# Reordering the first RMS norm of a two-block fp32 transformer kernel, and splitting its small input transfers over three semaphores

### Which function is being tuned?

```
def rmsnorm(x, g):
    y = x * rsqrt(mean(x * x, axis=-1, keepdims=True) + EPS)
    return y * g

xn = rmsnorm(x, ln_mix_g)
z = xn @ w_in + b_in                 # q, k, v, pool, two gates
... sliding-window attention, pooling, gated merge, w_o
... PEER layer (top-k over product keys, 16384 experts), final norm
... second block: dilated attention, spatial gating, gated feed-forward
```

### What was edited?

The four tiles' squares and reciprocals are issued without waiting for transposed tiles: the gain of a tile comes two tiles later on VectorE, and so does the high part on ScalarE. The first three weight items, one of which was split between tiles, are split after all four tiles on both engines. The transposes wait for the tables only (now the first small transfer), the gains for the columns only, the negated sinks for the third transfer. The order of GpSimd's norm work stays the same.

```diff
             def turn_norm(norm, tile):
                 s = norm.normed[tile % 2]
                 pe.wait_ge(*at("normed", norm.tag, tile))
-                pe.wait_ge(*at("small_in"))
+                pe.wait_ge(*at("tables_in"))
...
-            for step in turns(4, TILES, 1):
-                for k, tile in step:
-                    if k == 2:
-                        turn_norm(mix_norm, tile)
+            for tile in range(TILES):
+                turn_norm(mix_norm, tile)
...
-            A.dma_start(columns[:, :], t["columns"]).then_inc(*up("small_in", by=16))
-            A.dma_start(tables[:, :], t["tables"]).then_inc(*up("small_in", by=16))
+            A.dma_start(tables[:, :], t["tables"]).then_inc(*up("tables_in", "tables_in", by=16))
+            A.dma_start(columns[:, :], t["columns"]).then_inc(*up("columns_in", "columns_in", by=16))
             A.dma_start(v_sink_rows[:, :], t["rows"][0:1, 0:144].to_broadcast([P, 144])).then_inc(
-                *up("small_in", "small_in", by=16))
-
-            for step, now_ in enumerate(turns(4, TILES, 1)):
-                for k, tile in now_:
-                    if k == 1:
-                        norm_scale(mix_norm, tile)
-                    if k == 3:
-                        norm_high(mix_norm, tile)
-                if step == 4:
-                    split_next()
-            split_next()
-            split_next()
+                *up("sinks_in", "sinks_in", by=16))
+
+            for tile in range(TILES):
+                norm_scale(mix_norm, tile)
+                if tile >= 2:
+                    norm_high(mix_norm, tile - 2)
+            norm_high(mix_norm, TILES - 2)
+            norm_high(mix_norm, TILES - 1)
+            for _ in range(LEAD):
+                split_next()
...
-            for step, now_ in enumerate(turns(4, TILES, 1)):
-                for k, tile in now_:
-                    if k == 0:
-                        norm_square(mix_norm, tile)
-                    if k == 1:
-                        norm_inverse(mix_norm, tile)
-                    if k == 2:
-                        dve.wait_ge(*at("small_in"))
-                        norm_gain(mix_norm, tile)
-                if step == 4:
-                    split_next()
-            split_next()
-            split_next()
-            dve.wait_ge(*at("small_in"))
+            for tile in range(TILES):
+                norm_square(mix_norm, tile)
+                norm_inverse(mix_norm, tile)
+                if tile >= 2:
+                    dve.wait_ge(*at("columns_in"))
+                    norm_gain(mix_norm, tile - 2)
+            norm_gain(mix_norm, TILES - 2)
+            norm_gain(mix_norm, TILES - 1)
+            for _ in range(LEAD):
+                split_next()
+            dve.wait_ge(*at("sinks_in"))
             V.tensor_scalar(neg_sinks[:, :], sink_row, -1.0, None, ALU.mult).then_inc(*up("neg_sinks", "neg_sinks"))
...
-            for step, now_ in enumerate(turns(4, TILES, 1)):
-                for k, tile in now_:
-                    if k == 3:
-                        norm_low(mix_norm, tile)
-                if step == 4:
-                    split_next()
-            split_next()
-            split_next()
+            for tile in range(TILES):
+                norm_low(mix_norm, tile)
+            for _ in range(LEAD):
+                split_next()
```

### What does the profiler show before the change?

One profiled execution on the slowest core, in us unless ns is written; L12 is line 12 of the kernel. 1 busy time (PEld: TensorE's weight loads), 2 busy tenths in 40 slices (PEclk: granted clock), 3 DMA queues, 4 the chain that ended last, 5 costly groups with the idle time before them and its releaser, 6 DMA issues.

```text
span 2389.9 us, 27222 instructions
## 1 busy us (share of the span) xinstructions
PE 2238.9 (94%) x11009; PEld 1921.3 (80%) x11009; DVE 1501.9 (63%) x2323; ACT 986.9 (41%) x1434; POOL 606.6 (25%) x337
## 2 busy tenths in 40 slices
PE   6999998999899999989999999999899777999998
PEld 4756887889899988978888988888678556888887
DVE  3574345799998988847767777877841734332233
ACT  3453333333348988833333333323333434222322
POOL 1000002335453444414524434444110012000000
PEclk9999999999999999999999999999999768999999
DMA  4101233226358989987888878999422102222222
GB/s 148 54 18 66 98 123 114 72 89 211 115 177 286 346 338 343 344 298 287 324 292 313 322 290 332 370 357 346 180 80 88 36 14 75 98 96 98 97 96 80
DMA packets 127549, 448.63 MB, mean 188 GB/s; under 512 B 9408, under 2 KB 58688, under 8 KB 98752
## 3 DMA queue, kind: packets, MB, share of 16 engines
q1 hardware_dynamic: 31536, 225.46, 26.5%
q0 software_dynamic: 36864, 134.23, 15.5%
q10 hardware_dynamic: 59024, 87.20, 10.2%
HBM read 403.86 MB, written 42.99 MB: 187 GB/s over the span
## 4 chain that ended last, share of the span: by engine, by line
PE 64%; DVE 21%; ACT 9%; DMA 3%; issue 2%; ACTq 0%; POOL 0%; DVEq 0%
PE bank L432 20%; PE bank L434 20%; PE bank L433 20%; ACT hot_w L1163 3%; ACT staged L1178 2%; DVE low L1437 2%; ACT high L924 2%; DVE hot L1786 1%; DMA row_xt_low<-in_u_experts,row_i 1%; DMA raw<-in_v_experts 1%; PE bank L842 1%; DVE top_i L1649 1%; PE bank L584 1%; DVE key_score L1651 1%; DVE top_i L1655 1%
## 5 line engine op out<-in xcount | busy, mean ns | idle before, releaser
L1437 DVE TENSOR_TENSOR low<-raw,high 128x2048 fp32r<-128x2048 f32 x183 | 419.5, 2297 | 540.0 <-ACT high L924 538.6
L432 PE MATMUL bank<-xt_high,high 128*128 128x384 f32 (+1 forms) x1736 | 639.0, 368 | 28.3 <-ACT hidden L1118 11.7
L433 PE MATMUL bank<-xt_low,high 128*128 128x384 f32 (+1 forms) x1736 | 624.9, 360 | 0.0
L434 PE MATMUL bank<-xt_high,low 128*128 128x384 f32 (+1 forms) x1736 | 624.5, 360 | 0.0
L924 ACT ACTIVATE high<-raw 128x2048 fp32r<-128x2048 f32 x211 | 402.7, 1912 | 271.0 <-DMA raw<-in_weights 142.8
L432 PEld LDWEIGHTS bank<-xt_high,high 128*128 128x128 f32 x1736 | 330.1, 190 | 69.5 <-issue 37.0
L434 PEld LDWEIGHTS bank<-xt_high,low 128*128 128x128 f32 x1736 | 329.4, 190 | 28.7
L433 PEld LDWEIGHTS bank<-xt_low,high 128*128 128x128 f32 x1736 | 330.2, 190 | 27.0 <-issue 0.2
L432 PE MATMUL bank<-high,weight_high 128*128 128x512 f32 x768 | 299.1, 389 | 0.6 <-DVE weight_low L1827 0.5
L434 PE MATMUL bank<-high,weight_low 128*128 128x512 f32 x768 | 299.0, 389 | 0.0
L433 PE MATMUL bank<-low,weight_high 128*128 128x512 f32 x768 | 299.0, 389 | 0.0
(11 more groups left out here) (256 smaller groups left out, 3194.8 us busy)
## 6 DMA issues: line engine op xcount, KB each, us to landing
raw<-in_weights SPq DMA_DIRECT2D x83, 1024.0 KB, 4.8
raw<-in_u_tiles SPq DMA_DIRECT2D x64, 1024.0 KB, 6.7
raw<-in_v_experts SPq DMA_DIRECT2D x64, 1024.0 KB, 6.9
expert_gates<-staged ACTq DMA_DIRECT2D x12, 2048.0 KB, 11.3
gate_in<-expert_gates ACTq DMA_DIRECT2D x32, 768.0 KB, 10.6
spilled_hidden<-hidden ACTq DMA_DIRECT2D x20, 768.0 KB, 8.0
hidden<-spilled_hidden ACTq DMA_DIRECT2D x20, 768.0 KB, 8.5
resid<-in_x SPq DMA_DIRECT2D x4, 512.0 KB, 6.5
```

The costliest lines, as they stand in the source:

```text
L432: T.matmul(o, l[0], r[0], start=first, stop=False)
L433: T.matmul(o, l[0], r[1], start=False, stop=False)
L434: return T.matmul(o, l[1], r[0], start=False, stop=last)
L1437: V.tensor_tensor(low_items[n % RING][:, :], raw_items[n % RING][:, :], high_items[n % RING][:, :].bitcast(F32), ALU.subtract).then_inc(*u ...
```

### How fast was the old version?

| what | value |
|---|---|
| median of three runs | 2392.71 us |
| profiled execution: its time, and its span | 2391.8 us, 2389.9 us |
| TensorE matmul busy over the span | 2238.9 us (94%) |
| VectorE, ScalarE, GpSimd busy | 63%, 41%, 25% |
| mean granted TensorE clock | 0.966 |
| TensorE from 35 to 60 us | busy 25.0 of 25.0 us |
| TensorE from 25 to 30 us | busy 0 of 5.0 us |
| square and sum of one tile on VectorE | 1.23 us |
| low parts of one tile (two halves) on GpSimd, second tile | 2.50 us |
| first weight item: high part on ScalarE, low part on VectorE | 22.08 + 1.89 us, 24.00 + 2.29 us |

### What happened to the run time?

New time over old: 0.9984, so close to no change.

| | before | after |
|---|---|---|
| median, 16 runs each | 2392.75 us (2390.95 to 2395.83) | 2389.09 us (2386.32 to 2392.11) |
| profiled execution: time, span | 2391.8, 2389.9 us | 2387.56, 2385.6 us |
| first product of the q projection starts | 31.25 us | 27.46 us |

The ratio is 0.9984, 95% interval 0.9977 to 0.9992: 3.7 us faster (1.9 to 5.5). The first product starts 3.79 us sooner, where 7.2 had been expected, and in the two profiled executions the part behind it is as long as before: 2385.6 - 27.46 = 2358.1 us against 2389.9 - 31.25 = 2358.7 us. Executions of one kernel differ by 5 to 6 us, so that this close agreement is in part chance.

The account below looks back on a forecast made before the run. TensorE sets the end once its first product begins, behind GpSimd's last low part; that start moves from 31.25 to 24.0 us and the whole gain reaches the end: 2392.7 - 7.2 = 2385.5 us, range 2383.0 to 2388.8.

Parts of the forecast that it names:

- The term for the overlap: Before the first product: VectorE's split of item 0 overlaps GpSimd's last pair of low parts, adding about 0.8 us.
- GpSimd's undisturbed end: GpSimd's low parts of the tiles: three pairs of 2.5 us from 15.6 us on, ending at 23.1 us.
- GpSimd running slower beside VectorE: Low parts before the first product: named as a smaller loss of the gain, without a chance of its own.
- Transposes freed from the last small transfer: TensorE's transposes: need the tables alone, there by about 6.5 us, so start near 7.7 instead of 10.24 us.
- Squares and reciprocals run ahead: Norm chain: three tiles back to back, about 2 us each from 4.6; fourth tile scaled at 13.9, not 21.0 us.
- An earlier start reaches the end: Work behind the first product: not tied to the program's start, so the whole 7.2 us gain reaches the end.
- The clock as the way to a loss: Later dense matmuls: 20 us more at half speed add 10 us, giving 2395 us; chance of slower 0.04.

### Why was the prediction wrong: two engines that take turns were priced as a small slowdown?

**Main cause.** The change brought the last tile's scaling forward by 7 us, from 21.02 to 14.05 us, but 4.1 us were lost again on GpSimd. Without that loss TensorE's first product would have started near 23.4 us, 7.9 us sooner than before; it started at 27.46, 3.79 us sooner. GpSimd's two subtracts for the last tile, called halves below (low = gained - high, both operands in SBUF), came to lie beside VectorE's three splits of weight items (low = raw - high, both operands in SBUF), and the two engines ran in turn: two GpSimd halves of 1.26 us took 3.31 us each, and the splits of 2.29 us took 2.75, 3.36 and 3.35 us. With all three splits held until GpSimd was done, the same two halves took 1.26 us each and GpSimd ended at 23.09 us instead of 27.32. With the splits replaced by a fill that reads nothing, the halves took 1.27 us beside it, the first product started at 23.39 instead of 27.46 us, and the kernel took 2384.6 us where the kernel before the change took 2395.5 in the same set of runs.

The Trainium skill states this as a rule in "SBUF — State Buffer", section "Who interferes with whom": a VectorE instruction with two SBUF inputs contends with a GpSimd instruction that reads SBUF, and the one that comes second is blocked until the first has finished. The traces agree: each end lies about one instruction's length (1.13 us for a half, 2.15 us for a split) behind the other engine's end, and the fill, with no SBUF input, cost the halves nothing (1.27 us).

**The step that failed: the term for the overlap.** The prediction put GpSimd's undisturbed end at 23.1 us and added 0.8 us for VectorE's split of item 0 beside it, for a first product at 24.0. The undisturbed end was right (the last two halves began at 20.73, and 20.73 + 2 x 1.25 = 23.2; with the splits held back GpSimd ended at 23.09). The addition was 4.1 us: each of the last two halves lost 2.05 us (3.31 instead of 1.26). The price came from an excess of 1.5 us, seen before the change in a group of four halves (6.54 rather than 5.0 us); 0.8 us is that excess spread over the group, with two halves' share taken. Instruction by instruction that group was one half of 2.85 us and three of 1.27: a single wait behind one split, 24.00 to 26.29 us. And only item 0's split was counted beside the last pair, although the new order issues three in a row, so that every half issued among them waits one out. With the splits of items 1 and 2 held back, item 0's alone cost one half 2.06 us (3.32 instead of 1.26) and the other nothing: the term was too small even for the one split that it counted, and the second split doubled it. The prediction did name GpSimd running slower beside VectorE as a way to lose part of the gain, and gave it no price beyond the 0.8 us.

**Transposes freed from the last small transfer: right.** Expected to start near 7.7 us, they started at 8.15, behind the scaled tile and no longer behind a transfer at 10.24. The tables landed 5.2 us into the program (issued at 0.82, 4.4 us to landing). The 0.45 us missed is the first x tile: VectorE's first square began at 5.06 instead of 4.62 us. With only the semaphores separated and the transfers' order changed, and the old order of the norm kept, the first product started at 29.29 instead of 31.25 us, 1.96 us sooner.

**Squares and reciprocals run ahead: right.** The last tile was expected to be scaled at 13.9 us and was at 14.05, against 21.02 before.

**An earlier start reaches the end: right, within the noise.** The measured 2389.09 us is 3.7 us below before (1.9 to 5.5), and the first product starts 3.79 us sooner. In four more kernels, whose first product starts 2.0 to 7.9 us sooner than before, the shift also lies within the interval of the measured change. The agreement to 0.1 us is closer than the noise allows and so in part luck: the span behind the first product was 2358.1 us after and 2358.7 before, but up to 2364.0 us in a single execution of the others.

**The clock as the way to a loss: it did not come.** From 1700 to 2100 us the granted clock is 0.90, 0.83, 0.81 and 0.91 in stretches of 100 us, in the traces before and after alike. The prediction feared 2395 us if 20 us more of dense matmuls fell to half speed; the kernel took 2389.

### What carries over to other kernels?

When a stage is moved forward, look at what it will now lie beside, above all where VectorE and GpSimd both read two SBUF operands: count such pairs as one engine's time, not two. Take a group of instructions apart before its mean is used as a price; one of 2.85 us and three of 1.27 us say "one wait", and a mean of 1.64 us hides it. Where the consumer needs only the first of several splits, hold the others back: with the splits of items 1 and 2 behind GpSimd's last subtract, the first product moved from 27.46 to 25.25 us with one wait. The two orders tried here won back about half of the 4.1 us, since item 0's split is needed by the first product as well: with it ahead of GpSimd's last half the product started at 25.25 us, with it behind all of them at 25.47. In the time of the whole kernel neither can be told from the changed kernel (2386.3 and 2388.3 us against 2395.5 before, intervals that overlap its own); the traces show the shift.

### What did the runs show of the hardware?

A VectorE sum of squares (both inputs from SBUF) seems to delay GpSimd too: GpSimd's first half in the kernel after took 1.68 us instead of 1.26, ending 1.13 us behind the end of the square that ran from 12.17 to 13.39 us. In all four traces with the new order this half begins before a square has ended and takes 1.67 or 1.68 us; in both traces with the old order it begins after the square and takes 1.27. No run changed the square alone. VectorE's gains, which read PSUM and one SBUF operand, ran from 13.94 to 17.60 us beside halves of 1.26 to 1.28 us.

TensorE's first products after an idle stretch cost more than later ones, and by how much differs from trace to trace. In the six traces of this case, each of another kernel, the first 24 products (one q bank) took 7.06 to 8.60 us from the first product to the bank's copy, where a later bank takes 5.44 us; 6 to 13 of them took 0.63 us or more, the later ones about 0.39. In the kernel after, TensorE ended its transposes at 16.35 us and was idle until 27.46; the granted clock in stretches of 2 us:

```profile
18.00:20.00 2.00, 0.00 (x0) 0.00 (x0) 0.00 (x0) 2.00 (x2) 2.00 (x3) 1.00 0.89 377
20.00:22.00 2.00, 0.00 (x0) 0.00 (x0) 1.84 (x1) 2.00 (x3) 2.00 (x2) 0.51 0.00 0
...
28.00:30.00 2.00, 2.00 (x6) 1.59 (x5) 1.54 (x2) 0.00 (x0) 0.00 (x0) 0.50 0.00 0
30.00:32.00 2.00, 2.00 (x9) 1.61 (x9) 0.00 (x0) 0.00 (x0) 0.00 (x0) 0.93 0.00 0
```

(After the window and its length come busy us and counts of TensorE's matmuls and weight loads, VectorE, ScalarE and GpSimd, then the granted clock, then the DMA share and GB/s.) The 0.50 is the lower level, 1.2 GHz. With VectorE's three splits held until GpSimd was done, the clock was 0.50 until 30 us and 0.63 from 30 to 32 although products ran from 25.47, so of 5.8 us gained at the start against the kernel before only 4.4 us were left at the first q copy in that trace. "TensorE: Matmul & The Clock Gate" of the Trainium skill, Part 1, says the number of matmuls at the lower level after a start differs from run to run. The six traces agree, with 6 to 13 slow products, though no kernel here was traced twice. In the kernel before the granted clock is recorded as 1.00 from 31.2 to 34.4 us, and yet its first products took 0.63 us where later ones of the same shape took 0.39: there the duration of the matmuls tells the level, not the record.
